# First stage of a two-block layer: the third modulation chunk in a region of its own, squares summed on VectorE, and two projection tiles computed step by step

## The edit

The third chunk is loaded into RH, and the first four weight tiles are issued right behind the fourth chunk with no wait for a chunk to be read. VectorE adds seven of the eight squares, and TensorE sums two arrays instead of eight. Each modulation chunk is turned before the next one is multiplied. All remainders of h are made by VectorE; the remainder of the second weight tile is made by GpSimd, that of the first by VectorE ahead of the modulation. The first two projection tiles are computed together, both tiles at each of the eight steps, with the fifth chunk behind them. `split_two`, `stats_summed`, `square` and `sq_add` were there already and are called now:

```diff
--- before.py
+++ after.py
@@ -223,8 +223,7 @@
         ada_done = sem("ada_done")
         x_hi = sem("x_hi")
         x_lo = sem("x_lo")
-        h_lo = [sem("h_lo_dve"), sem("h_lo_pool")]
-        h_f = sem("h_f")
+        h_lo = sem("h_lo")
         oab_hi = sem("oab_hi")
         oab_lo = sem("oab_lo")
         moe_used = sem("moe_used")
@@ -423,9 +422,12 @@
                 return N_FIRST + PAIR_TILES + 16 + 4 * (p - 2 * FIRST_QUADS)
             return PAIR_TILES * p + 16 if p < 2 * FIRST_QUADS - 1 else N_FIRST - 4
 
-        def chunk_at(c):
-
-            return (4, 8, 0, 4)[c] if c < 4 else 4
+        def chunk_tiles(c):
+
+            if c == 2:
+                return RH[:, :, :].rearrange("p (t a) c -> p t (a c)", t=4)
+            a = 8 if c == 1 else 4
+            return ring[:, a:a + 4, :]
 
         def chunk_landed(c):
 
@@ -490,25 +492,22 @@
             sp.dma_start(rows[:, :], rows_d.partition_broadcast(P)).then_inc(c_in, 16)
             def load_chunk(c):
 
-                a = chunk_at(c)
                 if c < 4:
                     if c == 3:
                         sp.wait_ge(ada_full, 1)
-                    sp.dma_start(ring[:, a:a + 4, :],
+                    sp.dma_start(chunk_tiles(c),
                                  pre_d[4 * c:4 * c + 4].rearrange("t p d -> p t d")).then_inc(w_ada[c % 3], 16)
                     return
                 sp.wait_ge(ada_full, c)
                 for b in range(2):
                     n = 17 + 3 * (2 * (c - 4) + b)
-                    sp.dma_start(ring[:, a + 2 * b:a + 2 * b + 2, :],
+                    sp.dma_start(ring[:, 4 + 2 * b:6 + 2 * b, :],
                                  pre_d[n:n + 2].rearrange("t p d -> p t d")).then_inc(w_ada[0], 16)
 
             def load_tile(m):
 
                 if m >= 4:
                     sp.wait_ge(*used(m - 4))
-                elif m == 0:
-                    sp.wait_ge(ada_full, 3)
                 sp.dma_start(ring[:, home(m), :], pre_d[stored(m)]).then_inc(w_in[m % 4], 16)
 
             load_chunk(0)
@@ -670,13 +669,12 @@
 
             def ada_chunk(c):
 
-                a = chunk_at(c)
                 pe.wait_ge(*chunk_landed(c))
                 if c >= 2:
                     pe.wait_ge(ada_ev, c - 1)
                 for k in range(KT):
                     g = k % 4
-                    last = mm(ps[3 + c % 2][32 * g:32 * g + 32, :], cpad[:, k, :], ring[:, a:a + 4, k * P:(k + 1) * P],
+                    last = mm(ps[3 + c % 2][32 * g:32 * g + 32, :], cpad[:, k, :], chunk_tiles(c)[:, :, k * P:(k + 1) * P],
                               start=(k < 4), stop=(k >= 4))
                 last.then_inc(ada_full, 1)
 
@@ -758,19 +756,20 @@
             pe.wait_ge(consts, 1)
             pe.wait_ge(cact_ok, 1)
             ada_chunk(0)
-            stats(ST_H1, KT, 2)
+            ada_turn(0, 0, 0)
             ada_chunk(1)
-            ada_turn(0, 0, 0)
+            stats_summed(ST_H1, KT, 2)
+            ada_turn(1, 0, 0)
             ada_chunk(2)
-            ada_turn(1, 0, 0)
+            ada_turn(2, 0, 0)
             ada_chunk(3)
-            ada_turn(2, 0, 0)
             ada_turn(3, 0, 0)
 
             h = two(RBr, RGr)
-            for i in range(12):
-                split_column(PE_S1 + i, M_S1 + i, h,
-                             ready=(lambda k: (h_lo[k % 2], k // 2 + 1)) if i == 0 else None)
+            split_two(PE_S1, M_S1, h, lambda k: (h_lo, k + 1))
+            ada_chunk(4)
+            for i in range(2, 12):
+                split_column(PE_S1 + i, M_S1 + i, h)
                 if i % 2:
                     ada_chunk(4 + i // 2)
                 elif i:
@@ -1246,19 +1245,18 @@
             act.wait_ge(consts, 1)
             A(cpad[:, :, 0], V("c", 0, 8), ACT.Silu).then_inc(cact_ok, 1)
             act.wait_ge(x_in, 32)
-            norm(0, ST_H1, KT, 2, lambda k: RA[:, k, :], lambda k: None, eps1)
+            for k in range(KT):
+                square(ST_H1, k, RA[:, k, :])
+            root(0, ST_H1, KT, 2, eps1)
 
             act.wait_ge(ext_ok, 1)
             act.dma_start(ext_d, ext_row[:, :]).then_inc(ext_out, 16)
-            act.wait_ge(ada_full, 2)
             hi(0)
             hi(1)
 
             for k in range(KT):
                 act.wait_ge(mod_h, k + 1)
                 A(RBr[:, k, :], RD[:, k, :], ACT.Identity, bias=mod[:, k:k + 1]).then_inc(x_hi, 1)
-                if k % 2:
-                    A(RE[:, k, :], RD[:, k, :], ACT.Identity, bias=mod[:, k:k + 1]).then_inc(h_f, 1)
             for i in range(12):
                 hi(i + 2)
                 if i == 6:
@@ -1584,8 +1582,13 @@
                 dve.sem_inc(ang_ok, 1)
 
             dve.wait_ge(c_in, 32)
-            for c in range(4):
-                ada_out(c)
+            ada_out(0)
+            for k in range(1, KT - 1):
+                sq_add(ST_H1, k)
+            ada_out(1)
+            ada_out(2)
+            ada_out(3)
+            lo(0)
             dve.wait_ge(ada_done, 16)
             link(v.tensor_tensor(mod[:, 0:16], ps[0][:, 0:16], V("b_ada", 0, 16), ALU.add))
             link(v.scalar_tensor_tensor(A1, mod[:, 8:16], 1.0, V("g_mix", 0, 8), ALU.add, ALU.mult))
@@ -1595,19 +1598,16 @@
 
                 dve.wait_ge(x_hi, k + 1)
                 v.scalar_tensor_tensor(RGr[:, k, :], RD[:, k, :], mod[:, k:k + 1], RBr[:, k, :].bitcast(F32),
-                                       ALU.add, ALU.subtract).then_inc(h_lo[0], 1)
+                                       ALU.add, ALU.subtract).then_inc(h_lo, 1)
 
             for k in range(KT):
                 v.scalar_tensor_tensor(RD[:, k, :], RA[:, k, :], A1[:, k:k + 1], RINV[:, :], ALU.mult,
                                        ALU.mult).then_inc(mod_h, 1)
-                if k == 1:
-                    lo(0)
-                if k >= 2 and k % 2 == 0:
-                    h_rest(k - 2)
-            h_rest(6)
-            dve.wait_ge(mod_h, KT)
+                if k:
+                    h_rest(k - 1)
+            h_rest(KT - 1)
             dve.sem_inc(rinv_used, 1)
-            lo(1)
+            dve.wait_ge(w_split, 2)
             for i in range(12):
                 lo(i + 2)
                 if i >= 2 and i % 2 == 0:
@@ -2170,11 +2170,12 @@
             link(g.memset(MASK[:, :], 0.0))
             g.memset(MASK[0:64, 448:512], NEG)
 
-            for k in range(1, KT, 2):
-                pool.wait_ge(h_f, k // 2 + 1)
-                g.tensor_tensor(RGr[:, k, :], RE[:, k, :], RBr[:, k, :].bitcast(F32), ALU.subtract).then_inc(h_lo[1], 1)
-            pool.wait_ge(h_lo[0], 4)
-            pool.wait_ge(h_lo[1], 4)
+            pool.wait_ge(w_hi, 2)
+            pool.wait_ge(w_split, 1)
+            g.tensor_tensor(remainder(1), arrival(1)[2], part(1).bitcast(F32), ALU.subtract).then_inc(w_split, 1)
+            pool.wait_ge(w_split, 2)
+
+            pool.wait_ge(h_lo, KT)
             g.memset(RE[96:128, 0:8:2, :], 0.0)
             g.memset(RE[0:32, 1:8:2, :], 0.0)
             g.memset(RD[96:128, 0:8:2, :], 0.0)
```

## The program it belongs to

```
mod = silu(c) @ w_ada + b_ada                    # six parts of 1024
sh1, sc1, gt1, sh2, sc2, gt2 = split(mod, 6)
h = rms_norm(x, g_mix) * (1 + sc1) + sh1         # x: 512 tokens x 1024
proj = h @ w_in                                  # 1024 x 4000
q_lat, kv_lat, k_rope, q_b, k_b, v_b, gate_a, gate_b = split(proj)
...                                              # attention, mixture of experts, second block
```

## Where the time went without the edit

| what | value |
|---|---|
| median of 3 runs | 1399.88 us (1395.13 to 1401.97) |
| the profiled execution's own time | 1404.11 us |
| its span | 1402.4 us |
| TensorE (PE) busy | 1282.4 us, 91% |
| VectorE (DVE), ScalarE (ACT), GpSimd (POOL) busy | 604.3, 451.2 and 164.6 us |
| share of the chain that ended last | PE 75%, DMA 7%, DVE 6% |
| TensorE busy in 39 to 50, 50 to 60, 60 to 75, 75 to 105 us | 6.30, 10.00, 15.00, 30.00 us |
| granted clock of TensorE in the same stretches | 0.63, 0.73, 1.00, 1.00 |

### Its profile

The page is one execution under the profiler, slowest core; times in us unless marked ns, Lnnn a source line. Parts: engine busy times, 40 slices in busy tenths (PEclk is TensorE's granted clock), DMA queues, the critical chain, the costliest instruction groups (busy, mean ns, idle before and its releaser), DMA issues.

```text
span 1402.4 us, 17670 instructions
## 1 busy us (share of the span) xinstructions
PE 1282.4 (91%) x6932; PEld 907.5 (65%) x6932; DVE 604.3 (43%) x1105; ACT 451.2 (32%) x835; POOL 164.6 (12%) x136
## 2 busy tenths in 40 slices
PE   5899989999999799999997599999999888998996
PEld 2577556678887464444452488975668766886883
DVE  0654466553444434111110654235657455328443
ACT  2423236532222501111111531236644312346314
POOL 0300010000000000000000207014030454122000
PEclk9899999999999999999999799999999786999998
DMA  8565251023333769999999533310013000222201
GB/s 319 203 211 184 85 202 62 1 75 91 102 94 120 276 248 411 411 411 412 412 407 385 184 105 102 90 62 2 1 61 98 23 0 1 76 90 87 81 29 60
DMA packets 61777, 219.89 MB, mean 157 GB/s; under 512 B 6384, under 2 KB 6776, under 8 KB 61696
## 3 DMA queue, kind: packets, MB, share of 16 engines
q1 hardware_dynamic: 55440, 198.86, 39.3%
q10 hardware_dynamic: 3952, 11.52, 2.1%
q0 software_dynamic: 2304, 8.39, 1.6%
HBM read 203.52 MB, written 15.22 MB: 156 GB/s over the span
## 4 chain that ended last, share of the span: by engine, by line
PE 75%; DMA 7%; DVE 6%; issue 4%; ACT 4%; POOL 2%; SPq 0%; ACTq 0%; DVEq 0%; POOLq 0%
PE ps L613 11%; PE ps L614 11%; PE ps L615 11%; PE ps L898 6%; PE ps L879 4%; PE ps L919 3%; DMA ring<-in_w_moe 3%; PE ps L708 3%; PE ps L731 3%; PE ps L718 2%; PE ps L652 2%; PE ps L654 2%; PE ps L653 2%; PE ps L679 1%; PE ps L661 1%
## 5 line engine op out<-in xcount | busy, mean ns | idle before, releaser
L1508 DVE TENSOR_TENSOR ring_r<-ring,ring_r 128x1024 fp32r<-128x1024 f32 x116 | 143.7, 1243 | 245.7 <-ACT ring_r L1205 245.0
L1205 ACT ACTIVATE ring_r<-ring 128x1024 fp32r<-128x1024 f32 x116 | 121.3, 1053 | 208.3 <-PE ps L615 166.8
L613 PE MATMUL ps<-RB_r,ring_r 128*128 128x512 f32 x336 | 135.8, 404 | 6.3 <-DVE RG_r L1597 5.1
L614 PE MATMUL ps<-RG_r,ring_r 128*128 128x512 f32 x352 | 139.0, 395 | 0.0
L615 PE MATMUL ps<-RB_r,ring_r 128*128 128x512 f32 x336 | 132.8, 395 | 0.0
L613 PE MATMUL ps<-RC_r,ring_r 128*128 128x512 f32 x224 | 88.9, 397 | 3.6 <-POOL RD_r L2208 3.4
L615 PE MATMUL ps<-RC_r,ring_r 128*128 128x512 f32 x224 | 87.9, 392 | 0.0
L613 PEld LDWEIGHTS ps<-RB_r,ring_r 128*128 128x128 f32 x336 | 64.1, 191 | 25.0 <-issue 9.0
L614 PEld LDWEIGHTS ps<-RG_r,ring_r 128*128 128x128 f32 x352 | 67.4, 191 | 14.2 <-issue 0.7
L615 PEld LDWEIGHTS ps<-RB_r,ring_r 128*128 128x128 f32 x336 | 64.2, 191 | 13.9
L898 PE MATMUL ps<-ring,RH 128*64 128x512 f32 x320 | 71.9, 594 | 0.0
(11 more groups left out here) (413 smaller groups left out, 2565.7 us busy)
## 6 DMA issues: line engine op xcount, KB each, us to landing
ring<-in_w_moe SPq DMA_DIRECT2D x120, 512.0 KB, 15.5
ring<-in_w_post SPq DMA_DIRECT2D x68, 512.0 KB, 3.6
ring<-in_w_pre SPq DMA_DIRECT2D x48, 512.0 KB, 3.6
RE<-in_w_moe SPq DMA_DIRECT2D x44, 512.0 KB, 15.2
RF<-in_w_moe SPq DMA_DIRECT2D x40, 512.0 KB, 15.1
ring<-in_w_pre SPq DMA_DIRECT2D x16, 1024.0 KB, 7.1
expert_rows<-RD ACTq DMA_DIRECT2D x17, 512.0 KB, 6.7
ring<-in_w_pre SPq DMA_DIRECT2D x4, 2048.0 KB, 18.1
```

Source lines behind the costliest of these rows:

```text
L613: mm(out, part(m)[:, w], xh(k), start=first and k == 0, stop=False)
L614: mm(out, part(m)[:, w], xl(k), start=False, stop=False)
L1205: A(part(m), tile, ACT.Copy).then_inc(w_hi, 1)
L1508: v.tensor_tensor(remainder(m), arrival(m)[2], part(m).bitcast(F32), ALU.subtract).then_inc(w_split, 1)
```

## Timing with the edit

The edit hardly moved the run time (-0.41%).

The changed kernel took 1395.06 us (median of 9 runs, 1392.1 to 1398.38) beside 1401.24 us for the kernel before in the same sessions. The ratio is 0.9959, with a 95% interval of 0.9940 to 0.9979: a gain of 0.2 to 0.6%, some 6 us at the middle. The profiled span went from 1402.4 to 1396.5 us.

A forecast was written before the change was run, and what follows sets the result against it. The first 61 us were taken as bound by a serial chain: modulation, normalised rows, two projection tiles. Starting near 42.7 us, about 6 us and 8 us were to end near 56.5 us, 4.4 us less: 1395.5 us, range 1390.5 to 1401.0 us.

The forecast's parts named there:

- What is won in the first 61 us carries through: Behind the first two projection tiles TensorE is busy without a pause to 105 us, so the gain should carry through.
- Taking the sums of squares off TensorE doesn't bring the modulation forward: Modulation: chunks still arrive one after another, each turn waits for its chunk's copy; scaled rows start near 38.9 us.
- The 10.35 us that the prediction named: TensorE before the projection: time the sums of squares held it, given for the six of eight removed.
- The GpSimd subtraction that is left delays VectorE by about 2 us: VectorE making h: the one GpSimd subtraction left, twice as wide as that of 1.82 us, estimated 3.6 us, delays it.
- the 1.5 us that were allowed: Start of the scaled rows on VectorE: forecast near 38.9 us, as before, within 1.5 us.
- All of h is there near 52 us, after 16 VectorE operations of about 0.7 us: VectorE after the scaled rows start: all remainders of h its own, h complete near 52 us.
- TensorE waits for that weight remainder and starts near 42.7 us: First projection tiles: TensorE waits for GpSimd's remainder and starts near 42.7 us, as at 42.93 us before.
- The lower pace lasts about 6 us, and the pair ends near 56.5 us: First two tiles, no gaps: 2.3 steps at the lower pace, then 5.7 steps in 8 us; end 56.5 instead of 60.9 us.
- The slower side, in which TensorE stays at its lower clock through the modulation and both tiles: Three 1.9 us chunks double, eight steps take 20.5 us, ending near 1407 us; slower by over 0.5% given 0.06.

## Afterwards

### Why the prediction was right in its sum, and which of its steps missed

The prediction gave 4.4 us less, 1395.5 us in all, from the first stage alone; measured were 1395.06 us, a ratio of 0.9959 (0.9940 to 0.9979) to the kernel before, and in the profiles 5.5 us less at the fifth modulation chunk and 5.9 us less in the span.

That the forecast of 1395.5 us and the measured 1395.06 us lie 0.4 us apart is luck in part. The forecast took 4.4 us off 1399.88 us, the median of three runs; over nine runs the kernel before took 1401.24 us, and the gain is 6.2 us by the medians and 3 to 8 us by the interval.

The main cause is that two projection tiles now take each piece of h as it comes, fed by pieces that come evenly. From TensorE's first matmul on h to the fifth chunk it took 17.99 us before and takes 12.54 us now, and TensorE begins at the same time (42.93 and 42.90 us): that is the whole 5.5 us. Before, the first tile waited for pieces, 36 of the 48 matmuls of the two tiles were still to do when its fifth piece came, and the fifth chunk began 7.48 us after the last piece, behind a whole second tile. Now TensorE goes through all 48 matmuls without a wait, and the fifth chunk begins 3.84 us after the last piece. The pairing and the rest of the change carry about half each: from the complete modulation to the fifth chunk it took 22.42 us before, 20.58 us with the pairing alone, 20.17 us with the rest alone, and 17.51 us with both.

- The pairing: with only it taken out of the changed kernel the 12.54 us were 15.20 us, and the 3.84 us were 6.51 us, so it is worth 2.7 us of the 5.5 us. Up to 0.8 us of that is how long the lower clock happened to last: in another paired kernel, with the sums of squares put back on TensorE, the two were 13.30 and 4.62 us, which leaves 1.9 us. Added alone to the kernel before, it brought the 17.99 us down to 14.01 us.
- The rest of the change, with the pairing undone, took the 17.99 us to 15.20 us, 2.8 us: pieces of h came at an even 1.3 us, the last one 13.66 us after the modulation was complete instead of 14.94 us, and the 0.43 us pace ended after 5.2 us instead of 12.4 us. All remainders of h on VectorE, the first weight remainder ahead of the modulation and the earlier weight loads go together in every run that has them, so what each of them is worth isn't shown.
- TensorE's clock is a part of both and by itself worth 1.0 us. Before, the first tile's matmuls began 0.43 us apart until 55.38 us, while the granted clock averaged 0.63 and then 0.73. With five filler matmuls ahead of the first tile of the kernel before it was 1.00 from 39 to 60 us, and the time from the last piece to the fifth chunk fell from 7.48 to 6.47 us; the rest went into longer waits for h.
- The earlier last piece isn't a term of its own in the changed kernel: TensorE had some 17 matmuls left when that piece was done (3.84 us at 0.23 us), and only six of them need it.
- The modulation was complete 0.6 us earlier, which the later scaled rows took back. It is within what one and the same program shows: between two executions with the same program up to there it was complete at 37.93 and at 36.54 us. Summing the squares on TensorE again, with the old order of the turns, left the ratio at 0.9956 (0.9933 to 0.9979).

These distances are read from one execution of each kernel. By the times, the kernel with the pairing taken out and the kernel before with the pairing alone are both at 0.9983, and neither is clear of no change.

Point by point:

- What is won in the first 61 us carries through: right. The bias stage starts 5.5 us earlier, the second block's projections 4.7 us, and the span is 5.9 us shorter.
- Taking the sums of squares off TensorE doesn't bring the modulation forward: right. With all eight summed on TensorE again it was complete at 37.00 us, beside 37.93 and 36.54 us with seven added on VectorE. (The 10.35 us that the prediction names were those of all eight sums; its sum doesn't use them.)
- The GpSimd subtraction that is left delays VectorE by about 2 us: right in size, wrong in place. The subtraction was estimated at 3.6 us from one of half the width; it took 2.34 us, and VectorE's operation on 8 columns beside it took 2.29 us instead of 0.17 us in kernels with no such neighbour. So the whole subtraction was waited for once, ahead of the scaled rows, which began at 40.46 instead of 38.91 us, just outside the 1.5 us that were allowed. The Trainium skill (SBUF — State Buffer, "Who interferes with whom") says that a VectorE instruction with two SBUF inputs contends with a GpSimd instruction that reads SBUF, and calls the ports that the two share an exclusive lock. The trace agrees: the VectorE operation began 0.07 us after the subtraction and ended with it, 2.29 us beside 2.34 us.
- All of h is there near 52 us, after 16 VectorE operations of about 0.7 us: right. It was there at 51.60 us, 11.14 us after the scaled rows began.
- TensorE waits for that weight remainder and starts near 42.7 us: it started at 42.90 us, but the remainder was done at 40.41 us, and the wait was for the first piece of h. The step missed; the start came out the same because the blocked VectorE delayed h: TensorE began 4.97 us after the modulation was complete instead of 4.43 us, and the modulation was complete 0.57 us earlier.
- The lower pace lasts about 6 us, and the pair ends near 56.5 us: the terms, 42.7 and 6 and 8 us, add up to 56.7 us, so 4.2 us less and not 4.4 us. The pace was mis-sized: it lasted 2.9 us, and the pair ended at 55.44 us. Each matmul costs 0.2 us more at the lower pace, so 3 us less of it, some 7 matmuls, is about 1.4 us; TensorE was dense from the start, as forecast. In three other kernels with an even supply or with pairing it lasted 4.6 to 6.0 us, so the forecast wasn't a bad one for a single execution.
- The slower side, in which TensorE stays at its lower clock through the modulation and both tiles: it came in part. TensorE ran the second chunk in 3.64 us instead of 1.92 us, with 0.53 granted from 18 to 29 us; that chunk was done at 26.51 us, and TensorE then waited for VectorE's sum of the squares until 26.60 us. The sum of the two arrays behind it began at the lower clock and took 2.07 us, beside 1.12 us in an execution with the same program up to there, where the clock had risen before. From 29 to 39 us the clock was 1.00. The low level then came back in the idle time before the first tile, as before. (The terms of this rival, 5.7 us for the chunks and 20.5 us for the steps, end the pair at 68.9 us, 8 us later than before, which is nearer 1408 than 1407 us.)

After 4.5 to 6.6 us without a matmul the first tile began at the 0.43 us pace in all five kernels without fillers; with fillers ahead it began at 0.23 us. In the kernel before, with waits of 0.2 and 0.6 us between its steps, it went on at 0.43 us from 42.93 us, and only after it had been without waits from 49.89 us did the pace rise, at 55.38 us. The pair, with no waits from its start, was at 0.23 us after 2.9 us. With one tile at a time and pieces of h every 1.3 us the matmuls at 0.43 us were almost without waits too, and the full pace came after 5.2 us. The Trainium skill (TensorE: Matmul & The Clock Gate, "HAM oscillation — how this bites in real kernels") tells of a matmul loop whose waits for data are longer than its bursts and which is throttled again at every step, and advises an order in which TensorE stays busy. The traces agree in part: TensorE was at its lower level after the long idle time, while the waits between steps, up to 1.26 us with fillers ahead, didn't bring it down.

### What to carry to other kernels

Where a stage is fed piece by piece, the time behind the last piece counts: give the engine the work of two tiles for each piece, so that little is left when the last one comes. Once TensorE goes without waits, its first piece and its own pace set the end. See that the second tile's operands don't hold up the first piece: where VectorE made that tile's remainder ahead of the first piece, TensorE began 2.1 us later and half of the 4.0 us won behind that was lost. Read such a change from distances between marks: between two executions of the same program up to it one mark moved by 1.4 us, 0.4 us of which was there when the first squares began (17.74 and 17.34 us), and the granted clock from 18 to 29 us was 0.53 in one and 0.69 in the other.

### What was not expected of the hardware

In these traces the clock kept its level through short waits, whichever level that was. In the kernel before, waits of 0.2 and 0.6 us between the first tile's steps went with the 0.43 us pace from 42.93 us until the matmuls had followed each other without a wait for 5.5 us, from 49.89 to 55.38 us. In the same kernel with filler matmuls ahead, the same steps with longer waits (up to 1.26 us) ran at the full clock, 1.00 granted from 39 to 60 us. And the lower pace after an idle time lasted 2.9 to 6.0 us for the same dense pair of tiles.
